# Small parameters of the first block in two loads on another queue, and the LRU gate matmuls in other PSUM banks

## What was changed

Two parts, both in the first block. The rows of all small parameters are laid out on the host as one array of 110 rows of 128 (`first_rows`), the per-head ones as one 128x5 array with their constants (`first_heads`); both, and the positions, are loaded from ScalarE's queue at the start, and one transpose there turns all 110 rows. The sixteen single loads on SyncE's queue, the constant fills and the later transpose with its copy go. In the second part the gate matmuls change their banks, from (0, 0, 1, 1, 2, 2, 0, 0) to (2, 2, 1, 1, 0, 0, 2, 2), each pair waits only for the tile that its own bank held, and two columns of the first `w_out` slab (eight matmuls) stand between the third gate pair and the last.

```diff
         sp.dma_start(k.consts[:, P:], io["constants"][:, P:]).then_inc(sem.consts_loaded, 16)
-        sp.wait_ge(sem.rows_cleared, 1)
-        for dst, src in f.small_loads:
-            sp.dma_start(dst, src).then_inc(sem.small_loaded, 16)
-        for dst, src in f.row_loads:
-            sp.dma_start(dst, src).then_inc(sem.rows_loaded, 16)
-        sp.dma_start(k.pos[:, :], io["positions_2"][0].rearrange("(o s) -> o s", o=1).broadcast_to([P, S])).then_inc(sem.rows_loaded, 16)
         for t in range(N_FIRST):
...
+FIRST_ROWS_OF = [("norm", "norm_g", ND), ("ssd_w", "ssd_conv_w", TAPS * N_C), ("ssd_b", "ssd_conv_b", N_C), ("ssd_g", "ssd_norm_g", N_X),
+                 ("lru_w", "lru_conv_w", TAPS * N_L), ("lru_b", "lru_conv_b", N_L), ("lru_b_a", "lru_b_a", N_L),
+                 ("lru_b_x", "lru_b_x", N_L), ("lru_lambda", "lru_lambda", N_L), ("q_norm", "q_norm_g", 1), ("k_norm", "k_norm_g", 1)]
+
+
+def first_rows(arrays):
+
+
+    rows = [np.tile(arrays[name].reshape(r, -1), (1, P * r // arrays[name].size)) for _, name, r in FIRST_ROWS_OF]
+    heads = np.zeros((P, 5), np.float32)
+    heads[0:X_H, 0], heads[ROW_F:ROW_F + A_H, 0] = arrays["ssd_dt_bias"][0], arrays["forget_b"][0]
+    heads[0:32, 1], heads[32:64, 1], heads[:, 2] = 1.0, -1.0, 1.0
+    heads[0:X_H, 3], heads[0:X_H, 4] = arrays["ssd_a_log"][0], arrays["ssd_d"][0]
+    return np.concatenate(rows), heads
+
+
 def first_params(k, f, block):
...
+    at, cols = 0, {}
+    for name, _, r in FIRST_ROWS_OF:
         cols[name] = k.cols[:, at:at + r]
-        for c in range(0, P, src.shape[1]):
-            loads.append((k.rows[at:at + r, c:c + src.shape[1]], src))
         at += r
-    f.cols, f.n_rows, f.row_loads = cols, at, loads
+    f.cols, f.n_rows = cols, at
     of_layers, f.layer_rows = layer_params(k)
     @block.vector
     def _(dve):
-        nc.vector.memset(k.row_p[0:ROWS, 0:1], 0.0)
-        nc.vector.memset(k.row_p[0:32, 1:2], 1.0)
-        nc.vector.memset(k.row_p[32:64, 1:2], -1.0)
-        nc.vector.memset(k.row_p[0:ROWS, 2:3], 1.0)
-        nc.vector.memset(k.row_p[0:ROWS, 4:5], 0.0)
         nc.vector.memset(k.cs_rows[0:ROWS, :], 0.0)
-        nc.vector.memset(k.dec_rows[0:32, :], 0.0).then_inc(sem.rows_cleared, 1)
...
     @block.scalar
     def _(act):
-        act.dma_start(k.rows[0:ND, :], io["norm_g"][0].rearrange("(r c) -> r c", c=P)).then_inc(sem.norm_loaded, 16)
+        act.dma_start(k.rows[0:f.n_rows, :], io["first_rows"]).then_inc(sem.first_rows_loaded, 16)
+        act.dma_start(k.row_p[:, 0:5], io["first_heads"]).then_inc(sem.small_loaded, 16)
         act.dma_start(k.w_dtf[:, :, :], io["w_dtf"].rearrange("p (k c) -> p k c", k=ND)).then_inc(sem.dtf_loaded, 16)
         act.dma_start(k.c_raw[:, :], io["c_2"][0].rearrange("(p j) -> p j", j=ND)).then_inc(sem.c_loaded, 16)
+        act.dma_start(k.pos[:, :], io["positions_2"][0].rearrange("(o s) -> o s", o=1).broadcast_to([P, S])).then_inc(sem.pos_loaded, 16)
...
         pe.wait_ge(sem.ident_loaded, 16)
-        pe.wait_ge(sem.norm_loaded, 16)
-        nc.tensor.transpose(k.ps[:, 7, 0:ND], k.rows[0:ND, :], k.const("ident")[0:ND, 0:ND]).then_inc(sem.gain_turned, 1)
+        pe.wait_ge(sem.first_rows_loaded, 16)
+        nc.tensor.transpose(k.ps[:, 7, 0:f.n_rows], k.rows[0:f.n_rows, :], k.const("ident")[0:f.n_rows, 0:f.n_rows]).then_inc(sem.gain_turned, 1)
...
     def _(dve):
         dve.wait_ge(sem.gain_turned, 1)
-        nc.vector.tensor_copy(gain, k.ps[:, 7, 0:ND]).then_inc(sem.gain_copied, 1)
+        nc.vector.tensor_copy(k.cols[:, 0:f.n_rows], k.ps[:, 7, 0:f.n_rows]).then_inc(sem.gain_copied, 1)
...
     step = chain(dve, sem.pos_chain)
-    dve.wait_ge(sem.rows_loaded, 16 * f.n_row_loads)
+    dve.wait_ge(sem.pos_loaded, 16)
     step(nc.vector.tensor_copy(angle[:, :], k.pos[:, :]))
...
     @block.tensor
     def _(pe):
-        f.fill(pe, 3)
-        n = f.n_rows
-        pe.wait_ge(sem.consts_loaded, 32)
-        pe.wait_ge(sem.rows_loaded, 16 * f.n_row_loads)
-        nc.tensor.transpose(k.ps[:, 2, 0:n], k.rows[0:n, :], k.const("ident")[0:n, 0:n]).then_inc(sem.rows_turned, 1)
         f.fill(pe, 8)
         pe.wait_ge(sem.scans_done, 1)
         pe.wait_ge(sem.dec_done, 1)
-        pe.wait_ge(sem.rows_copied, 1)
+        pe.wait_ge(sem.consts_loaded, 32)
         for i, src in enumerate((k.sp_rows[0:32, 0:P], k.sp_rows[0:32, P:S], k.dec_rows[0:32, :], k.cs_rows[0:32, 0:P],
                                  k.cs_rows[0:32, P:S])):
...
         nc.scalar.activation(k.soft[0:ROW_F + A_H, 1, :], k.soft[0:ROW_F + A_H, 1, :], ACT.Exp).then_inc(sem.sp_exp, 1)
-        act.wait_ge(sem.small_loaded, 64)
+        act.wait_ge(sem.small_loaded, 16)
         nc.scalar.activation(k.row_p[0:X_H, 3:4], k.row_p[0:X_H, 3:4], ACT.Exp).then_inc(sem.rate_exp, 1)
...
     @block.vector
     def _(dve):
         step = chain(dve, sem.sp_chain)
-        n = f.n_rows
         rows = slice(0, ROW_F + A_H)
         y, e, w, w2 = (k.soft[rows, i, :] for i in range(4))
         sp = k.sp_rows[rows, :]
-        dve.wait_ge(sem.small_loaded, 64)
+        dve.wait_ge(sem.small_loaded, 16)
         dve.wait_ge(sem.stored, 1)
         step(nc.vector.tensor_scalar(y, k.dtf[rows, :], k.row_p[rows, 0:1], k.row_p[rows, 1:2], ALU.add, ALU.mult))
         nc.vector.scalar_tensor_tensor(e, y, -1.0, y, ALU.mult, ALU.min).then_inc(sem.sp_neg, 1)
-        dve.wait_ge(sem.rows_turned, 1)
-        nc.vector.tensor_copy(k.cols[:, ND:n], k.ps[:, 2, ND:n]).then_inc(sem.rows_copied, 1)
         dve.wait_ge(sem.rate_exp, 1)
         step(nc.vector.tensor_scalar(k.row_p[0:X_H, 2:3], k.row_p[0:X_H, 3:4], -1.0, None, ALU.mult))
         dve.wait_ge(sem.sp_exp, 1)
...
     nc, io, sem, cols = k.nc, k.io, f.sem, f.cols
     r, gate, a, t, xc, z = k.lru_r, k.lru_gate, k.lru_a, k.lru_t, k.lru_xc, k.z_lru
     mix = k.mix
-    gate_bank = (0, 0, 1, 1, 2, 2, 0, 0)
+    gate_bank = (2, 2, 1, 1, 0, 0, 2, 2)
     gate_ps = lambda n: k.ps[:, gate_bank[n], n % 2 * S:n % 2 * S + S]
     @block.tensor
     def _(pe):
         pe.wait_ge(sem.lru_conv, TAPS * N_L)
         pe.wait_ge(sem.later_loaded, 16 * f.n_later_loads)
-        pe.wait_ge(sem.stored, N_FIRST)
+        ready = {0: (sem.ssd_ready, 1), 2: (sem.att_ready, 1), 3: (sem.lru_ready, 1)}
+
+        def out_row(n, j):
+            slab = f.slab(RING_SLABS + n, D)
+            for m in range(4):
+                ins = nc.tensor.matmul(k.ps[:, 3 + j // 2, j % 2 * S:(j % 2 + 1) * S], slab[:, m, j * P:(j + 1) * P],
+                                       mix[:, 4 * OUT_ROWS[n] + m, :], start=n == 0 and m == 0 and j % 2 == 0,
+                                       stop=n == 3 and m == 3, skip_group_check=True)
+            return ins
+
+        early = 2
         for n in range(2 * N_L):
+            if n in (2, 4):
+                pe.wait_ge(sem.stored, N_FIRST - 2 + n // 2)
             if n == 6:
+                f.wait_slab(pe, RING_SLABS)
+                pe.wait_ge(*ready[0])
+                pe.wait_ge(sem.out_copied, N_A)
+                for j in range(early):
+                    out_row(0, j)
                 pe.wait_ge(sem.sigmoids, 2)
             ins = nc.tensor.matmul(gate_ps(n), k.lru_w[:, n // N_L, n % N_L, :], xc[:, n % N_L, :], start=True, stop=True)
             if n % 2:
                 ins.then_inc(sem.lru_gates, 1)
-        pe.wait_ge(sem.out_copied, N_A)
-        ready = {0: (sem.ssd_ready, 1), 2: (sem.att_ready, 1), 3: (sem.lru_ready, 1)}
-        for n, row in enumerate(OUT_ROWS):
-            f.wait_slab(pe, RING_SLABS + n)
-            if n in ready:
+        for n in range(len(OUT_ROWS)):
+            if n:
+                f.wait_slab(pe, RING_SLABS + n)
+            if n > 1:
                 pe.wait_ge(*ready[n])
-            slab = f.slab(RING_SLABS + n, D)
             for j in range(ND):
-                for m in range(4):
-                    ins = nc.tensor.matmul(k.ps[:, 3 + j // 2, j % 2 * S:(j % 2 + 1) * S], slab[:, m, j * P:(j + 1) * P],
-                                           mix[:, 4 * row + m, :], start=n == 0 and m == 0 and j % 2 == 0, stop=n == 3 and m == 3, skip_group_check=True)
+                if n or j >= early:
+                    ins = out_row(n, j)
                 if n < 3:
                     f.modulate(pe, LATE_STEPS[n * ND + j])
                 if n == 3 and j % 2:
```

More of the change, by code:

```diff
@@ L227 @@
 FIRST_SIGNALS = (
-    "x0_loaded x1_loaded ident_loaded consts_loaded dtf_loaded norm_loaded c_loaded rows_loaded small_loaded later_loaded "
-    "cleared picker_cleared rows_cleared pads_cleared x_squared rstd_ln rstd_done rstd_spread gain_turned gain_copied raw_turned raw_left raw_right u_done "
-    "c_done rows_turned rows_copied tile_done stored ada_step ada_summed ada_stored mods_turned mods_copied "
+    "x0_loaded x1_loaded ident_loaded consts_loaded dtf_loaded first_rows_loaded c_loaded pos_loaded small_loaded later_loaded "
```

(15 more changed lines are left out.)

## The program it belongs to

```python
def first_block(x, norm_g, w_in, ...):        # cut to what matters here
    h = rms_norm(x, norm_g)
    q, k, v, z_att, f, z_ssd, xbc, dt, x_lru, z_lru = split(h @ w_in)
    y_att = fox_attention(q, k, v, log_sigmoid(f + forget_b), q_norm_g, k_norm_g) * silu(z_att)
    y_ssd = ssd_mixer(xbc, dt, z_ssd, conv_w, conv_b, dt_bias, a_log, d_skip, norm_g)
    y_lru = rglru_mixer(x_lru, conv_w, conv_b, w_a, b_a, w_x, b_x, lam) * silu(z_lru)
    return x + concat(y_att, y_ssd, y_lru) @ w_out

def rglru_mixer(x_raw, conv_w, conv_b, w_a, b_a, w_x, b_x, lam):
    xc = causal_dwconv(x_raw, conv_w, conv_b)
    r = sigmoid(blockwise(xc, w_a) + b_a)     # two gates of 512 channels each
    i = sigmoid(blockwise(xc, w_x) + b_x)
    a = exp(-8 * r * softplus(-lam))
    ...                                       # a scan over the tokens
```

## Baseline

| what | value |
|---|---|
| time, median of 3 runs | 1917.81 us (1917.13 to 1922.51) |
| time of the profiled execution | 1920.83 us |
| its span in the trace | 1919.0 us |
| mean granted TensorE clock | 0.918 |

### Profiler output for the unedited kernel

How to read it: one execution, slowest core, us unless ns; L and a number is a source line. 1 busy time by engine, 2 the same in 40 slices (tenths; PEclk the granted TensorE clock), 3 DMA queues, 4 the chain that set the end, 5 groups by cost and what they waited for, 6 DMA issues and landing times.

```text
span 1919.0 us, 24028 instructions
## 1 busy us (share of the span) xinstructions
PE 1604.3 (84%) x10673; PEld 1078.2 (56%) x10673; DVE 548.8 (29%) x1105; ACT 312.0 (16%) x611; POOL 16.8 (1%) x26
## 2 busy tenths in 40 slices
PE   8999999999999986756566699999999766766665
PEld 6786778878888832212122287788887322222222
DVE  5786755546412210100000156321122000000001
ACT  1432315222101110000000152221011000000001
POOL 0010000000000000000000000000000000000000
PEclk9999999999999998888887899999999988777887
DMA  7797654148577399999999941234864999999997
GB/s 283 274 345 284 256 183 142 46 180 311 212 310 281 154 418 431 430 431 432 431 430 431 412 172 46 89 132 138 341 249 187 431 433 431 431 430 431 431 428 301
DMA packets 88427, 585.80 MB, mean 305 GB/s; under 512 B 10184, under 2 KB 13184, under 8 KB 67712
## 3 DMA queue, kind: packets, MB, share of 16 engines
q1 hardware_dynamic: 87664, 580.34, 74.7%
q10 hardware_dynamic: 656, 3.87, 0.5%
HBM read 583.12 MB, written 1.08 MB: 304 GB/s over the span
## 4 chain that ended last, share of the span: by engine, by line
PE 48%; DMA 33%; DVE 3%; issue 1%; ACT 1%; SPq 0%; ACTq 0%; DVEq 0%
DMA expert_halves<-in_w_exp_down 32%; PE ps L1404 11%; PE ps L2780 9%; PE ps L2385 9%; PE ps L2400 4%; PE ps L2425 3%; PE ps L2803 3%; PE ps L1407 1%; DMA late_ada<-in_w_ada 1%; PE ps L2759 1%; PE ps L1395 1%; PE ps L1983 0%; PE ps L1952 0%; DVE base_products L2151 0%; PE ps L1993 0%
## 5 line engine op out<-in xcount | busy, mean ns | idle before, releaser
L2780 PE MATMUL ps<-expert_halves,gathered 128*32 128x512 f32 x2048 | 311.5, 764 | 192.7 <-DMA expert_halves<-in_w_exp_up 121.6
L2780 PEld LDWEIGHTS ps<-expert_halves,gathered 128*32 128x32 f32 x2048 | 76.6, 135 | 417.2 <-issue 197.4
L1404 PE MATMUL ps<-h,ring 128*128 128x256 f32 x1152 | 260.6, 382 | 0.0
L1404 PEld LDWEIGHTS ps<-h,ring 128*128 128x128 f32 x1152 | 215.7, 190 | 35.3 <-issue 4.4
L2944 DVE TENSOR_TENSOR gate_up_rows<-gate_up_rows,ps 128x512 f32<-128x512 f32 x16 | 11.0, 688 | 725.4 <-PE ps L2780 725.4
L2780 PE MATMUL ps<-expert_halves,gate_up_turned 128*32 128x512 f32 x1024 | 146.6, 724 | 78.0 <-DMA expert_halves<-in_w_exp_down 70.9
L2385 PE MATMUL ps<-h,ring 128*128 128x256 f32 x768 | 168.5, 382 | 0.0
L2385 PEld LDWEIGHTS ps<-h,ring 128*128 128x128 f32 x768 | 147.0, 192 | 20.7 <-issue 0.4
L294 PE MATMUL ps<-u,ring 128*128 128x256 f32 x640 | 145.5, 385 | 0.0
L2780 PEld LDWEIGHTS ps<-expert_halves,gate_up_turned 128*32 128x32 f32 x1024 | 35.4, 129 | 176.6 <-issue 85.3
L294 PEld LDWEIGHTS ps<-u,ring 128*128 128x128 f32 x640 | 121.2, 192 | 19.9 <-issue 3.7
(11 more groups left out here) (502 smaller groups left out, 1489.6 us busy)
## 6 DMA issues: line engine op xcount, KB each, us to landing
expert_halves<-in_w_exp_gate SPq DMA_DIRECT2D x30, 4096.0 KB, 43.1
expert_halves<-in_w_exp_up SPq DMA_DIRECT2D x30, 4096.0 KB, 43.3
expert_halves<-in_w_exp_down SPq DMA_DIRECT2D x26, 4096.0 KB, 43.5
ring<-in_w_in SPq DMA_DIRECT2D x31, 2048.0 KB, 8.9
ada_ring<-in_w_ada SPq DMA_DIRECT2D x32, 1024.0 KB, 7.1
ring<-in_w_gate SPq DMA_DIRECT2D x12, 2048.0 KB, 8.6
late_ada<-in_w_ada SPq DMA_DIRECT2D x16, 1024.0 KB, 11.0
expert_halves<-in_w_exp_down SPq DMA_DIRECT2D x8, 2048.0 KB, 9.3
```

What stands on the lines that cost most here:

```text
L1404: ins = nc.tensor.matmul(k.ps[:, IN_BANK[t], 0:S], slab[:, j, c:c + w], k.h[:, j, :], start=j == 0, stop=j == ND - 1)
L2780: ins = nc.tensor.matmul(k.ps[r, bank, :], left[:, at + j, r], rows[:, i, :], start=at + j == 0, stop=last and j == 3)
```

## Measured

New time over old: 0.995, so faster.

The change made the kernel faster: 1909.90 us, median of 9 runs (1908.20 to 1915.60), against 1919.99 us before, median of 9 (1917.11 to 1922.51). The ratio is 0.995, with a 95% interval of 0.9939 to 0.9961, so 7.5 to 11.7 us. The profiled execution took 1914.67 us (span 1912.9 us, mean granted clock 0.921); it lies near the slow end of its runs, and a part of why is in its trace.

What follows compares the result with a forecast made beforehand. The prediction took the first block to be bounded by TensorE's few waits. Its terms, 2.4 + 1.9 - 0.4 + 3.1, summed to 7 us gained; it forecast 1911.3 us, in 1908.5 to 1916.0.

Steps and rivals of the forecast that it cites:

- The standstill: First block, before the late turn of the small rows: removing TensorE's 2.22 us wait and the 0.29 us turn gains about 2.4 us.
- The clock behind the standstill: Tile after TensorE's wait for the positions: 5.4 us at clock 0.68; if that wait caused the dip, 1.9 us return.
- The earlier loads: Kernel start: some 190 KB moved ahead of the first activations could delay it by up to 0.7 us; 0.4 taken.
- The gates: First block's gates: no 0.56 us wait for the last stored tile, two output columns fill the 2.55 us wait; 3.1 us gained.
- The gain reaches the end: After the first block: TensorE and expert loads by turns are released by TensorE's progress, so the 7 us should reach the end.

## Review

### Why the prediction was right

The forecast of 1911.3 us, in a range of 1908.5 to 1916.0 and more likely faster than not, held: 1909.90 us. The mechanism was the one forecast. The main cause is that TensorE, which sets the pace of the first block, lost three waits (2.2 to 4.2 us for the late positions, 0.56 us for the last stored tile, 2.55 us for the gates' sigmoids) and with them the falls of its clock behind two of them. With the loads and the early turn alone the kernel took 1914.07 us against 1920.63 (ratio 0.9969, 0.9958 to 0.998; about 6 us); with the gates and early columns alone 1915.58 us (0.9977, 0.9968 to 0.9986; about 4.4 us); together they make about the 0.995 of the whole change. The forecast sum, 7 us, was too small: the ratio gives 7.5 to 11.7.

That the time came out only 1.4 us from the forecast is partly luck. The gain was under-sized (7 us against 10.1 between the medians), and the time before that the forecast had, a median of three runs (1917.81 us), lay 2.2 us below the median of nine (1919.99 us): two errors that partly cancel. Nor does 1911.3 follow exactly from the sum; 1917.81 - 7 is 1910.8.

- *The standstill, forecast at 2.4 us with its turn.* Right in kind, mis-sized. It ended when the positions landed, at 25.0 and 25.1 us in two traces, whenever it began; so it was 2.22 us in one and 4.19 us in the other, whose first tile had begun 1.8 us earlier. One trace showed the wait's length in one execution, not its typical size. The positions landed 8.2 us after their issue at 2.76 us in the changed kernel, and about 8.4 us after their issue at 16.55 us before: the issue was late, not the transfer. The Trainium skill, DMA: Bandwidth & Descriptors, "Issuing engines are not separate DMA queues", says that loads issued from several engines share the same DMA engines and that only the issue time is saved; these two landings agree: the transfer took about as long from either queue.
- *The clock behind the standstill, forecast at 1.9 us if the standstill caused it.* It did: with seven matmuls that nobody reads put into the standstill of the kernel before, the tiles behind it took 3.5 us at a granted clock of 1.00, where both traces with the standstill show 0.68 there and 5.4 us for the tile.
- *The earlier loads, forecast to delay the start by 0.4 us.* Not seen at the start: the first half of x let TensorE begin at 5.13 to 5.31 us in four traces with the loads moved, and at 5.46, 5.71 and 6.83 us in three without. Seen, and larger, at the first slab of `w_in`: issued at 2.1 us in all seven traces, it landed at 13.9 to 14.5 us with the loads moved and at 12.4 to 13.5 us without, about 1.4 us later on average. TensorE waited for it in two of the four traces (1.24 and 0.28 us). So one load that lands at a fixed time has taken the place of another: where the first tile ran at full speed the eight tiles that lead the block were done 24.4 us behind this landing, at 38.83 to 38.98 us, 5.4 us earlier than before (44.35 and 44.30), not the 3.9 us of the forecast (2.4 + 1.9 - 0.4).
- *Another possible source of the first part's gain, the third slab.* With the sixteen small loads gone from SyncE's queue it was issued at 11.2 to 11.9 us in place of 15.9 to 17.0. That gave TensorE nothing: in the three traces with the old loads it waits for no slab in the first 290 us.
- *What the forecast did not have: the first tile.* In one of three traces of the moved loads, those without added matmuls, it ran at nearly half speed, 6.53 us in place of 3.62, which put the end of the eight tiles at 42.35 us instead of 38.95. In the kernel before with the filled standstill it took 5.52 us. The clock first rose at 17.4 and 14.8 us in these two traces and at 8.3 to 12.1 us in the other five. The cause is open: TensorE's early work had pauses of 1.57 and 0.71 us in the slowest trace, but none between its sixteen transposes in the other slow one. Before, such a loss went into the standstill, up to its length, as the start 1.8 us earlier did; now no late positions hide it. The Trainium skill, TensorE: Matmul & The Clock Gate, "What's actually happening", says that TensorE's clock is held down unless the engine has been busy, and that how many matmuls run at the low clock at the start differs between runs; the traces agree (6.53, 5.52 and 3.62 us for the same tile).
- *The gates, forecast at 3.1 us.* The waits themselves gave 3.3 us: the 0.56 us, and 2.71 us between first gate and second block (66.10 to 66.11 us in four traces with the early columns, against 68.82). The forecast let the early columns outlast the wait that they fill by some 0.5 us; its rows give 3.62 - 2.55 = 1.1, and the last gate pair came 0.7 us later behind the first (6.10 us against 5.37), at no cost, since the columns are then done. Behind the old 2.55 us wait the clock had also fallen in two of three traces that keep it: the two columns behind it took 5.30 us there and 3.62 in the third. The trace of before was the third, so the forecast had no term for it. Two thirds of 1.7 us is 1.1 us more, an estimate from three traces.
- *The second block's start, which the forecast did not have either.* TensorE waits 2.42 to 2.43 us for VectorE there in all seven traces. The clock fell behind this wait in all three traces that keep the gates' wait (0.72, 0.75 and 0.68 over 4 us) and in none of the four with the early columns. From the block's first matmul to the end of its first eighteen matmul instructions, the wait between them included, it took 5.7 to 5.9 us in the three and 5.1 us in the four: 0.6 to 0.8 us more for the second part. Why the early columns should matter there is open. With this the second part comes to about 5 us (3.3 + 1.1 + 0.7, an estimate), within the 2.7 to 6.1 us of its ratio.
- *The gain reaches the end.* In the two traces of the change the second block began 7.2 and 7.9 us earlier, and their spans are 6.1 and 7.6 us shorter. From there to the end it took 1633 to 1639 us in all seven traces, changed or not; that spread is as large as the gain of one part, so the sizes of the parts rest on the medians of many runs and on the first 290 us of the traces.

Still open: what decides whether the clock falls behind a given wait, when it first rises, and which part of the spread of 1908 to 1916 us comes from it. With four matmuls that nobody reads before the first tile the changed kernel took 1906.87 us; that this beats the change itself is not shown.

### What to carry to other kernels

A wait on the engine that sets the pace may cost more than its length, since the clock can fall behind it; look at the matmul spacing behind each wait, not only at the idle time, and in more than one trace. A wait for something that lands at a fixed time also hides what comes before it: remove it, and the start of the kernel, or the next load to land, begins to count. Small loads at the end of a long issue line can be moved to the front of an idle queue, at a price for the large loads beside them (here about 1.4 us for the first slab), and work that is ready can fill the wait for another engine, if its banks are free.

### What the runs showed of the hardware

The granted clock's column read 1.00 while the first tile's matmuls were spaced at 0.43 us in place of 0.22, up to the trace's first clock record at 17.41 us: ahead of the first record the spacing tells the clock, the column does not. A fall of the clock cost 1.7 to 1.9 us where TensorE was busy throughout it (5.30 against 3.62 us, 8.83 against 7.13, 5.4 against 3.5) and 0.6 to 0.8 us at the start of the second block, where it otherwise waits again (0.83 us). The falls came behind waits of 1.65 to 4.19 us, and waits of the same lengths (1.67 and 2.55 us in the trace of before) also passed without one. A 2 MB load issued at 2.1 us landed 10.3 to 11.4 us later with 0.17 MB moved on ScalarE's queue beside it in the first 14 us, and 11.8 to 12.4 us later with 0.36 MB.
